# Spectra and forward transforms of a long convolution folded by token parity, and set at other places among the projection groups

### Which function is being tuned?

```python
u_h = short_conv3(u_h, conv_w[l], conv_b[l])
hv, hx1, hx2 = jnp.split(u_h, 3, axis=-1)
filt = hyena_filters(S, ...)              # (sin MLP @ w_out) * exp(-t*|deltas|), two-sided, then rfft
z = fft_long_conv(hv, filt[:, 0], flt_bias[l, 0]) * hx1
z = fft_long_conv(z, filt[:, 1], flt_bias[l, 1]) * hx2
y_h = z * jax.nn.silu(z_h)

def fft_long_conv(u, h_f, bias):
    L = u.shape[1]
    u32 = u.astype(jnp.float32)
    y = jnp.fft.irfft(jnp.fft.rfft(u32, n=2 * L, axis=1) * h_f[None], n=2 * L, axis=1)[:, :L]
    return (y + u32 * bias.astype(jnp.float32)).astype(u.dtype)
```

### What does the change do?

The tokens of the transforms are grouped by parity instead of by halves: tile 0 holds the even tokens, tile 1 the odd ones, by strided reads in `f_out` and `turn` and by a new row order of the constant matrices. The frequencies of the second half are those of the first mirrored. `f_spec` and `dft` compute the even and the odd part at the first 128 frequencies only, and VectorE forms the sum (first half) and the difference (second, mirrored half); in `dft` the odd part is accumulated on the even part in PSUM after ScalarE has copied the even part. The inverse transform's products are the same in number. `dft`, `idft` and the second `turn` stand at later places in the list, and `bias` stands after group 3 instead of group 2.

```diff
--- before.py
+++ after.py
@@ -70,21 +70,23 @@
     after = {
         0: [("lam", 0, 0), ("f_sine", 0, 0)],
         1: [("f_sine", 1, 0), ("lam_out", 0, 0)],
-        2: [("f_sine", 2, 0), ("turn", 0, 0), ("bias", 0, 0)],
-        3: [("f_out", 0, 0)],
+        2: [("f_sine", 2, 0), ("turn", 0, 0)],
+        3: [("bias", 0, 0), ("f_out", 0, 0)],
         4: [("f_out", 1, 0)],
         5: [("f_spec", 0, 0)],
         6: [("f_spec", 1, 0)],
-        7: [("dft", 0, 0), ("scores", 0, 0)],
-        8: [("dft", 0, 1), ("mix", 0, 0)],
-        9: [("weigh", 0, 0), ("idft", 0, 0), ("scores", 1, 0)],
-        10: [("turn", 1, 0), ("mix", 1, 0), ("values", 0, 0)],
-        11: [("weigh", 1, 0), ("dft", 1, 0), ("scores", 2, 0)],
-        12: [("dft", 1, 1), ("mix", 2, 0), ("values", 1, 0)],
+        7: [("scores", 0, 0)],
+        8: [("mix", 0, 0)],
+        9: [("weigh", 0, 0), ("scores", 1, 0)],
+        10: [("mix", 1, 0), ("dft", 0, 0), ("values", 0, 0)],
+        11: [("weigh", 1, 0), ("scores", 2, 0)],
+        12: [("mix", 2, 0), ("dft", 0, 1), ("values", 1, 0)],
         13: [("weigh", 2, 0), ("scores", 3, 0)],
-        14: [("mix", 3, 0), ("values", 2, 0)],
-        15: [("weigh", 3, 0), ("idft", 1, 0)],
-        16: [("values", 3, 0)],
+        14: [("mix", 3, 0), ("idft", 0, 0), ("values", 2, 0)],
+        15: [("weigh", 3, 0), ("turn", 1, 0)],
+        16: [("values", 3, 0), ("dft", 1, 0)],
+        17: [("dft", 1, 1)],
+        19: [("idft", 1, 0)],
         18: [("heads_out", 0, 0)],
         21: [("heads_turn", 0, 0)],
     }
@@ -233,6 +235,7 @@
         sg = view(big1, KT, S)
         sgh = view(LOW + 3072, KT, S)
         mT = view(big1 + 2048, KT, S)
+        even = view(big1 + 2048, 2, 512)
         big2 = big1 + 4096
         absd = view(big2, 4, 512)
         hn = view(big2, TT, 2, 512)
...
@@ -616,21 +619,18 @@
                         for q in range(4):
                             if c == 1:
                                 pe.wait_ge(sm["fo_used"], l * 8 + q + 1)
-                            mm(bank[4 + q][:, :], fa[0:64, 2, c * P:(c + 1) * P],
+                            mm(bank[4 + q][:, :], fa[0:64, 2, c::2],
                                fwo[0:64, q * 512:(q + 1) * 512], start=True, stop=True).then_inc(sm["fo_ps"], 1)
                     elif name == "f_spec":
 
                         pe.wait_ge(sm["fold_ready"], l + 1)
-                        for kt in range(2):
+                        if c == 1:
+                            pe.wait_ge(sm["fp_done"], l * 4 + 2)
+                        for t in range(TT):
                             for ri in range(2):
-                                q = 2 * kt + ri
-                                if c == 1:
-                                    pe.wait_ge(sm["fp_done"], l * 8 + q + 1)
-                                for t in range(TT):
-                                    lhs = (FCt, FSt)[ri][:, t, kt * P:(kt + 1) * P]
-                                    rhs = hf[:, t, c, :] if ri == 0 else hn[:, t, c, :]
-                                    ins = mm(bank[4 + q][:, :], lhs, rhs, start=(t == 0), stop=(t == TT - 1))
-                                ins.then_inc(sm["fp_ps"], 1)
+                                src = (hf, hn)[ri][:, t, c, :]
+                                mm(bank[4 + 2 * t + ri][:, :], (FCt, FSt)[ri][:, t, 0:P], src,
+                                   start=True, stop=True).then_inc(sm["fp_ps"], 1)
                     elif name == "turn":
 
                         if c == 0:
@@ -642,18 +642,17 @@
                         for t in range(TT):
                             for j in range(4):
                                 ins = nc.tensor.transpose(bank[2 + t][:, j * P:(j + 1) * P],
-                                                          src[:, j, t * P:(t + 1) * P], ident)
+                                                          src[:, j, t::2], ident)
                             ins.then_inc(sm["turn_ps"], 1)
                     elif name == "dft":
 
                         if h == 0:
                             pe.wait_ge(sm["utok_ready"], l * 4 + 2 * c + 2)
                         else:
-                            pe.wait_ge(sm["spec_ready"], l * 4 + 2 * c + 1)
+                            pe.wait_ge(sm["du_ready"], l * 4 + 2 * c + 2)
                         for ri in range(2):
-                            for t in range(TT):
-                                ins = mm(bank[2 + ri][:, :], (FCt, FSt)[ri][:, t, h * P:(h + 1) * P], utok[:, t, :],
-                                         start=(t == 0), stop=(t == TT - 1))
+                            ins = mm(bank[2 + ri][:, :], (FCt, FSt)[ri][:, h, 0:P], utok[:, h, :],
+                                     start=(h == 0), stop=True, skip_group_check=True)
                         ins.then_inc(sm["dft_ps"], 1)
                     elif name == "idft":
 
@@ -668,7 +667,7 @@
                                 ins.then_inc(sm["idft_ps"], 1)
                     elif name == "scores":
                         if c == 0:
-                            pe.wait_ge(sm["fp_done"], l * 8 + 8)
+                            pe.wait_ge(sm["fp_done"], l * 4 + 4)
                         else:
                             pe.wait_ge(sm["sc_ready"], l * 4 + c)
                         for t in range(TT):
@@ -1282,9 +1281,13 @@
                             F(decay[:, q % 2, :], absd[:, q, :], ACT.Exp,
                               scale=cst[:, C_TNEG + c:C_TNEG + c + 1]).then_inc(sm["fo_decay"], 1)
                     elif name == "f_spec":
-                        for q in range(4):
-                            act.wait_ge(sm["fp_ps"], l * 8 + 4 * c + q + 1)
-                            F(H[:, c, q // 2, q % 2, :], bank[4 + q][:, :], ACT.Copy).then_inc(sm["fp_done"], 1)
+                        for ri in range(2):
+                            act.wait_ge(sm["fp_ps"], l * 8 + 4 * c + ri + 1)
+                            F(H[:, c, 1, ri, :], bank[4 + ri][:, :], ACT.Copy).then_inc(sm["fh_ready"], 1)
+                    elif name == "dft" and h == 0:
+                        act.wait_ge(sm["dft_ps"], l * 4 + 2 * c + 1)
+                        for ri in range(2):
+                            F(even[:, ri, :], bank[2 + ri][:, :], ACT.Copy).then_inc(sm["du_ready"], 1)
                     elif name == "turn":
                         for t in range(TT):
                             act.wait_ge(sm["turn_ps"], l * 4 + 2 * c + t + 1)
@@ -1636,18 +1639,35 @@
                                     link(ins)
                             ins.then_inc(sm["fold_ready"], 1)
                     elif name == "dft":
-                        if c == 0 and h == 0:
-                            dve.wait_ge(sm["fp_done"], l * 8 + 8)
-                        dve.wait_ge(sm["dft_ps"], l * 4 + 2 * c + h + 1)
-                        C, Sn = bank[2][:, :], bank[3][:, :]
-                        re, im = H[:, c, h, 0, :], H[:, c, h, 1, :]
-                        link(v.tensor_tensor(tmp[:, 0, :], C, re, ALU.mult))
-                        link(v.tensor_tensor(tmp[:, 1, :], Sn, im, ALU.mult))
-                        link(v.tensor_tensor(Y[:, h, 0, :], tmp[:, 0, :], tmp[:, 1, :], ALU.add))
-                        link(v.tensor_tensor(tmp[:, 0, :], Sn, re, ALU.mult))
-                        link(v.tensor_tensor(tmp[:, 1, :], C, im, ALU.mult))
-                        v.tensor_tensor(Y[:, h, 1, :], tmp[:, 0, :], tmp[:, 1, :], ALU.subtract).then_inc(sm["spec_ready"], 1)
-                        dve.wait_ge(sm["spec_ready"], l * 4 + 2 * c + h + 1)
+                        if h == 0:
+                            continue
+                        dve.wait_ge(sm["du_ready"], l * 4 + 2 * c + 2)
+                        dve.wait_ge(sm["dft_ps"], l * 4 + 2 * c + 2)
+                        for half in range(2):
+                            re, im = H[:, c, half, 0, :], H[:, c, half, 1, :]
+                            if half == 0:
+                                C, Sn = bank[2][:, :], bank[3][:, :]
+                            else:
+
+                                C, Sn = even[:, 0, :], even[:, 1, :]
+                                link(v.scalar_tensor_tensor(C, C, 2.0, bank[2][:, :], ALU.mult, ALU.subtract))
+                                link(v.scalar_tensor_tensor(Sn, Sn, -2.0, bank[3][:, :], ALU.mult, ALU.add))
+                            link(v.tensor_tensor(tmp[:, 0, :], C, re, ALU.mult))
+                            link(v.tensor_tensor(tmp[:, 1, :], Sn, im, ALU.mult))
+                            link(v.tensor_tensor(Y[:, half, 0, :], tmp[:, 0, :], tmp[:, 1, :], ALU.add))
+                            link(v.tensor_tensor(tmp[:, 0, :], Sn, re, ALU.mult))
+                            link(v.tensor_tensor(tmp[:, 1, :], C, im, ALU.mult))
+                            v.tensor_tensor(Y[:, half, 1, :], tmp[:, 0, :], tmp[:, 1, :], ALU.subtract).then_inc(sm["spec_ready"], 1)
```

(21 more changed lines are left out.)

### What does the profiler show before the change?

The page is one execution under the profiler, slowest core; times in us unless marked ns, Lnnn a source line. Parts: engine busy times, 40 slices in busy tenths (PEclk is TensorE's granted clock), DMA queues, the critical chain, the costliest instruction groups (busy, mean ns, idle before and its releaser), DMA issues.

```text
span 2054.5 us, 28569 instructions
## 1 busy us (share of the span) xinstructions
PE 1970.8 (96%) x12004; PEld 1088.6 (53%) x12004; DVE 657.8 (32%) x1432; ACT 372.7 (18%) x776; POOL 115.3 (6%) x98
## 2 busy tenths in 40 slices
PE   7999999999998999999999988999999999999998
PEld 5677775667774866777765544232323233232322
DVE  3254112345212474343439953010101010101112
ACT  3312102213102222233330012010101010101001
POOL 0000000000000000000006620000000000000000
PEclk9999999999999999999999988999999999999999
DMA  8245565335466222734321225989898989898984
GB/s 318 82 164 189 220 267 227 123 127 200 195 280 257 82 82 100 289 123 185 123 103 79 86 103 199 368 358 366 350 364 344 361 353 375 337 378 341 391 352 180
DMA packets 44037, 483.98 MB, mean 236 GB/s; under 512 B 5108, under 2 KB 6772, under 8 KB 10328
## 3 DMA queue, kind: packets, MB, share of 16 engines
q1 hardware_dynamic: 39136, 471.73, 57.9%
q10 hardware_dynamic: 4248, 9.07, 1.3%
q0 software_dynamic: 576, 2.10, 0.3%
HBM read 479.07 MB, written 10.10 MB: 238 GB/s over the span
## 4 chain that ended last, share of the span: by engine, by line
PE 83%; DMA 8%; DVE 6%; issue 1%; ACTq 1%; ACT 1%; SPq 0%; POOL 0%; DVEq 0%
PE bank L912 17%; PE bank L566 14%; PE bank L942 10%; PE bank L865 7%; DMA arena<-in_wgu 5%; PE bank L877 4%; PE bank L729 3%; PE bank L558 3%; PE bank L551 3%; PE bank L735 3%; PE bank L579 2%; PE bank L991 2%; PE bank L632 1%; DMA arena<-bias_rows 1%; PE bank L664 1%; PE bank L1086 1%
## 5 line engine op out<-in xcount | busy, mean ns | idle before, releaser
L912 PE MATMUL bank<-arena 128*32 128x512 f32 x4096 | 464.9, 600 | 19.9 <-DMA arena<-in_wgu 19.0
L566 PE MATMUL bank<-arena 128*128 128x256 f32 x1408 | 314.4, 382 | 0.0
L912 PEld LDWEIGHTS bank<-arena 128*32 128x32 f32 x4096 | 133.8, 111 | 332.4 <-issue 304.9
L566 PEld LDWEIGHTS bank<-arena 128*128 128x128 f32 x1408 | 265.9, 191 | 54.6 <-issue 19.4
L942 PE MATMUL bank<-arena 128*32 128x512 f32 x2112 | 238.2, 595 | 0.0
L2038 DVE TENSOR_TENSOR arena<-arena,bank 128x256 f32<-128x256 f32 x64 | 27.0, 422 | 591.2 <-ACT arena L1434 541.0
L865 PE MATMUL bank<-arena 128*128 128x256 f32 x704 | 153.7, 379 | 0.1
L865 PEld LDWEIGHTS bank<-arena 128*128 128x128 f32 x704 | 133.6, 190 | 21.8 <-issue 4.1
L942 PEld LDWEIGHTS bank<-arena 128*32 128x32 f32 x2112 | 62.9, 109 | 133.4 <-issue 132.7
L1434 ACT ACTIVATE arena<-bank 128x256 f32<-128x256 f32 x64 | 24.6, 385 | 546.7 <-PE bank L912 546.6
L2284 POOL TENSOR_TENSOR arena<-arena 128x512 f32<-128x512 f32 x64 | 81.3, 1270 | 293.1 <-DVE arena L2092 290.6
(11 more groups left out here) (435 smaller groups left out, 1924.7 us busy)
## 6 DMA issues: line engine op xcount, KB each, us to landing
arena<-in_wgu SPq DMA_DIRECT2D x88, 2048.0 KB, 10.9
arena<-in_w SPq DMA_DIRECT2D x46, 2048.0 KB, 8.1
arena<-in_wdn SPq DMA_DIRECT2D x88, 1024.0 KB, 8.0
arena<-in_modw SPq DMA_DIRECT2D x24, 2048.0 KB, 7.9
arena<-in_wf SPq DMA_DIRECT2D x11, 3072.0 KB, 10.4
arena<-in_flt_deltas ACTq DMA_DIRECT2D x2, 1024.0 KB, 11.6
slot_rows<-arena ACTq DMA_DIRECT2D x7, 192.0 KB, 3.3
cst<-in_consts SPq DMA_DIRECT2D x1, 1162.0 KB, 8.6
```

What stands on the lines that cost most here:

```text
L566: ins = mm(bank[b][:, j * S:(j + 1) * S], w[:, col:col + P], hT[:, k, :], start=(k == 0), stop=(k == KT - 1))
L912: ins = mm(bank[w % 2][32 * j:32 * j + 32, :], hTe[:, k, TOK * b:TOK * b + TOK], wslot[c % RING][:, k, :], start=(k == 0), stop=(k == KT - ...
```

### What were the times without the change?

| | |
|---|---|
| median of 3 runs | 2057.82 us (2055.75 to 2058.72) |
| profiled execution, its own time | 2056.35 us |
| profiled execution, its span | 2054.5 us |
| TensorE busy | 1970.8 us (96%) |
| VectorE busy | 657.8 us (32%) |
| ScalarE busy | 372.7 us (18%) |
| mean granted TensorE clock | 0.98 |

### What did the forecast say?

The prediction took TensorE to bound the first block's two layers. Dropped products (27.5 us) and moved bias products (7 us) were summed to 34 us off 2057.8, giving 2023.5 us, 2017 to 2033 eight times in ten.

### Faster or slower?

The kernel now needs 1.6% less time.

The changed kernel took 2025.63 us, the median of four runs (2022.33 to 2026.85), against 2058.27 us for the kernel before, timed beside it (2055.75 to 2062.1). The ratio is 0.9837, with a 95% interval of 0.9818 to 0.9857: 32.6 us less. The forecast was 2023.5 us with a range of 2017 to 2033, so the time lies inside it.

The account below looks back on a forecast made before the run.

Parts of the forecast that it names:

- TensorE bounds the two layers, so a product dropped is its length won: First block's two layers, 46 to 108 us: TensorE runs without a gap, so each dropped multiplication shortens the span by its length.
- 0.87 us a product, 14 us a layer, 27.5 us in all: Spectrum steps fall from eight products to four, forward-transform steps from four to two: 32 fewer, about 27.5 us saved.
- the 34 us that were taken off: Predicted total saving: 27.5 us from dropped products plus 7 us from moved bias products, off 2057.8 us.
- Bias products one group later: TensorE's 6.0 us wait for rows goes, products give 1 to 2 us, a copy wait costs 0.7: net about 7 us.
- VectorE's chain of 14 operations stays hidden: Forward transform's chain, about 10 us, should hide behind two groups, 14 us and more, before the inverse transform.
- The prediction's strongest way to the other side: VectorE's chain, queued behind attention work, ends 10 us late four times; 34 us lost, about 2064 us; slower 0.03.
- The later stages shift whole: Stages after the two layers start on counts of groups, so they should move earlier as a whole.

### Why was the prediction right?

The main cause of the outcome is the 32 products that TensorE no longer runs. It worked almost without a gap there (in the trace of the kernel before it waited 0.9 us in all from 52 to 310 us in layer 0, and 0.9 us from 346 to 630 us in layer 1), so each dropped product shortened the program by its own length. The changed kernel was 32.6 us faster than the kernel before. With 32 products issued a second time in it, and all else as changed, it took 2055.2 us beside 2060.7 us for the kernel before, so 5.5 us were left and about 27 us hang on the products. The smaller part is the wait for the relative-bias rows: with only those products moved, the kernel took 2054.5 us beside 2060.7 us.

- *TensorE bounds the two layers, so a product dropped is its length won.* Right. A layer fell from 319.06 to 305.69 us in the traces, by 13.4 us. A filter-spectrum step went from 7.09 to 3.65 us and a forward-transform step from 3.43 to 1.72 us.
- *0.87 us a product, 14 us a layer, 27.5 us in all.* Right in kind, 0.8 us too much: two layers gave 26.7 us. (By its own figures the sum was 27.8 us, and with the 7 us below 34.8 us, not the 34 us that were taken off.) By the steps' own lines layer 1 saves 13.7 us; the two turns with strided operands took 2.12 us together where they had taken 1.90, and the layer's first steps some 0.2 us more.
- *Bias products one group later: about 7 us, as the rows of the relative-bias table have then landed.* In the traced pair it was 7.0 us, by the parts foreseen: the 6.0 us wait gone, the products at 3.63 for 5.41 us, a new wait of 0.7 us. That the rows are there is not so in each execution, and that they were there in the changed kernel's trace was luck: they came 0.2 us before TensorE was free. Of the four traced kernels with this move two still waited. With the move alone the rows landed 1.6 us later than in the trace of the kernel before, TensorE came to them at 44.8 us and waited 2.7 us, and the products stayed at 5.41 us. With the products folded but the transforms at their old places it waited 1.0 us. By its median the move alone brought 6.2 us, by the traces of that kernel and the kernel before 4.6 us.
- *VectorE's chain of 14 operations stays hidden.* Right: in layer 0's first convolution it ran 10.1 us and ended 8.0 us before TensorE came to the inverse transform. The move of the transforms to later places in the list is what makes it so, though by itself it showed no gain (2060.05 beside 2060.72 us). Folded, but with the transforms at their old places, the kernel took 2060.0 us. There the attention weights stood behind the chain on VectorE, TensorE waited 24.3 us for them in four places, and its slower clock after those waits cost about 9 us more. The prediction's strongest way to the other side was a related loss, a chain that ends too late for the inverse transform, at about 2064 us; at the new places it did not come.
- *The later stages shift whole.* The traced pair differs by 33.75 us where layer 1 begins its output projection and by 29.5 us at the end of the span. The six kernels' traces, all with the same code there, took 1427.5 to 1434.6 us from layer 1's output projection to the end, and that of the kernel before is the shortest of the six. Nothing here points to a cost that the change brings to the later stages, and the medians give 32.6 us, close to those 33.75.

### What carries over to other kernels?

Where the chain of waits is one engine's work without a gap, a change is worth the work that it takes from that engine, and moving steps to other places in the order brought nothing by itself here. Such moves decide whether the gain is kept: before work is moved onto an idle engine, look at what else waits in that engine's order, not only at the next step of the same transform. A wait that ends in a DMA's landing is covered by a fixed amount of work only in those executions where the landing is early enough, so read its margin and not the wait alone.

### What did the runs show of the hardware?

A wait of some 7 us cost TensorE more than its length. In the kernel with folded products but the transforms at their old places, the granted clock was 1.00 before the first such wait of layer 1, 0.50 in the 5.6 us behind it, which is 1.2 GHz for 2.4, and 0.99 after that; four transposes took 1.12 us there against 0.44. The Trainium skill says on the page "TensorE: Matmul & The Clock Gate", in Part 1, that the array's clock is gated to half when TensorE has been idle and comes back once it is busy; this trace agrees.

Shorter waits were followed by the same. Behind the 2.7 us for the bias rows, in the kernel that moved only the bias products, the granted clock was 0.68 over the four products, which took 5.41 us for 3.63. Three of the six traces have a wait of 1.3 to 1.6 us near 21 us: there the clock from 21 to 31 us was 0.83 and the next projection group took 8.86 us. In the three traces without that wait it was 1.00, and the group took 7.17 us.

Once even a wait of 0.7 us was followed by it. In the changed kernel with its 32 products issued a second time, TensorE waited that long for the bias copy and then worked without a gap at a low clock; the changed kernel, with the same wait at the same place, stayed at full clock. The windows of the first and then of the second (length us, TensorE busy us and records, granted clock, DMA share, GB/s):

```profile
50.00:55.00 5.00, 4.31 (x10) 0.93 0.79 338
55.00:60.00 5.00, 5.00 (x11) 0.50 0.01 2
60.00:66.00 6.00, 6.00 (x26) 0.91 0.01 3
```

```profile
50.00:55.00 5.00, 4.31 (x10) 1.00 0.74 315
55.00:60.00 5.00, 5.00 (x24) 1.00 0.02 5
```

It cost 3.3 us there (the filter output and the next group took 14.1 us, against 10.8). What made the difference stays open.

In the changed kernel's timeline a VectorE operation of 0.35 us took 1.41 us while GpSimd added its modulation sum:

```profile
140.22 1.27 POOL L2292 TENSOR_TENSOR arena<-arena 128x512 f32<-128x512 f32 x1 [18.78 <-ACT arena L1262]
140.23 1.41 DVE L1708 TENSOR_SCALAR arena<-arena,small 128x256 f32<-128x256 f32 x1
...
142.19 0.35 DVE L1708 TENSOR_SCALAR arena<-arena,small 128x256 f32<-128x256 f32 x1
```

It ended 0.15 us after GpSimd's operation. The same line took 1.40 to 1.41 us at three other places (159.89, 445.92 and 465.58 us), each time beginning with such an operation on GpSimd. The Trainium skill's page "SBUF — State Buffer", under "Who interferes with whom", says that only the port pair shared by these two engines causes contention and that it is an exclusive lock; this pair of rows agrees. Here TensorE did not wait for it.
